# Starting the output projection with the recurrence half of row tiles 2 and 3 in a two-pass hybrid encoder layer

## The diff under test

The output stage begins with the recurrence half of row tiles 2 and 3, in the order in which the eight banks were last used in the input stage. ScalarE copies these eight half sums from PSUM to a new SBUF buffer `part` of 128 x 2 x 2048 fp32, which lies over a piece of `xT`. The recurrence half of tiles 0 and 1 follows in the banks as they come free, then their attention half; tiles 2 and 3 later run their attention half only. VectorE adds `part` to ALPHA times the residual in one more operation for each of the two tiles. The loads move: `woA` waits for the pass's last turn to land; in pass 0 the first three weight blocks of pass 1 wait for the layer norm's constants, and the loads of `xT` for pass 1 wait until VectorE has read `part` of tile 3; two of the residual loads go one place forward.

```diff
# Plan: at the end of each pass, the banks by the step that used them last
+            self.first_out.append(sorted(range(8), key=lambda b: used[b]))
...
+    part = sb("part", [128, 2, D], F32, at=xT_at + 9216)
...
# TensorE
-        def y_part(p, t, cg, rows):
+        def y_part(p, t, cg, rows, first=8, last=7):
             b = (t % 2) * 4 + cg
             for k in rows:
...
-                ins = e.matmul(PS[:, b, :], lhsT=uT[:, k, t * 128:t * 128 + 128], rhs=rhs, start=(k == 8), stop=(k == 7))
-            if rows[-1] == 7:
+                ins = e.matmul(PS[:, b, :], lhsT=uT[:, k, t * 128:t * 128 + 128], rhs=rhs, start=(k == first),
+                               stop=(k == last))
+            if rows[-1] == 15 == last:
+                yp_mm.on(ins)
+                free[b] = (yp_a, 4 * (2 * p + t - 2) + cg + 1)
+            elif rows[-1] == 7:
...
             e.wait_ge(lr_d.sem, NLD * (8 * p + 7))
             e.wait_ge(woB_in.sem, 16 * 8)
+            for b in PL.first_out[p]:
+                bank_wait(b)
+                y_part(p, 2 + b // 4, b % 4, list(range(8, 15)), last=15)
+            e.wait_ge(lr_d.sem, NLD * 8 * (p + 1))
+            for t in (2, 3):
+                for cg in range(4):
+                    y_part(p, t, cg, [15], last=15)
             for t in range(2):
                 for cg in range(4):
                     bank_wait(4 * t + cg)
-                    y_part(p, t, cg, list(range(8, 15)))
-            e.wait_ge(lr_d.sem, NLD * 8 * (p + 1))
-            for t in range(2):
-                for cg in range(4):
-                    y_part(p, t, cg, [15])
+                    y_part(p, t, cg, list(range(8, 16)))
...
                     bank_wait((t % 2) * 4 + cg)
-                    y_part(p, t, cg, list(range(8, 16)) + list(range(8)))
+                    if t < 4:
+                        y_part(p, t, cg, list(range(8)), first=0)
+                    else:
+                        y_part(p, t, cg, list(range(8, 16)) + list(range(8)))
...
# ScalarE, ahead of its sums of squares
+            for t in (2, 3):
+                for cg in range(4):
+                    e.wait_ge(yp_mm.sem, 4 * (2 * p + t - 2) + cg + 1)
+                    yp_a.on(e.copy(out=part[:, t - 2, cg * 512:(cg + 1) * 512], in_=PS[:, (t % 2) * 4 + cg, :]))
...
# VectorE
+                if t in (2, 3):
+                    e.wait_ge(yp_a.sem, 4 * (2 * p + t - 1))
+                    n = yp_d.on(e.scalar_tensor_tensor(out=yy[:, yb, :], in0=yy[:, yb, :], scalar=ALPHA, in1=part[:, t - 2, :],
+                                                       op0=ALU.mult, op1=ALU.add))
+                    e.wait_ge(yp_d.sem, n)
                 for cg in range(ncg):
                     e.wait_ge(y_mm.sem, PL.ym[(p, t, cg)])
-                    part = yy[:, yb, cg * 512:(cg + 1) * 512]
-                    n = yev_d.on(e.scalar_tensor_tensor(out=part, in0=part, scalar=ALPHA, in1=PS[:, (t % 2) * 4 + cg, :],
+                    cols = yy[:, yb, cg * 512:(cg + 1) * 512]
+                    n = yev_d.on(e.scalar_tensor_tensor(out=cols, in0=cols, scalar=1.0 if t in (2, 3) else ALPHA, in1=PS[:, (t % 2) * 4 + cg, :],
...
# GpSimd's DMA queue
             e.wait_ge(lr_d.sem, NLD * (8 * p + 7) + 1)
+            last = PL.un_end[p] - 1
+            e.wait_ge(tr_in[last % RT].sem, 16 * (last // RT + 1))
             for cg in range(4):
...
             if p == 0:
+                e.wait_ge(ln_in.sem, 32)
                 for i in range(3):
                     wload(1, i)
                 e.wait_ge(v_mm.sem, PL.vn[(0, 7)])
                 e.wait_ge(ip_done.sem, PL.ip_end[0])
-                e.wait_ge(ln_in.sem, 32)
+                e.wait_ge(yp_d.sem, 2)
                 for k in range(16):
                     xload(1, k)
...
# SyncE's DMA queue
             e.wait_ge(woA_in[1].sem, 16 * (p + 1))
             xr_load(0)
+            e.wait_ge(woA_in[2].sem, 16 * (p + 1))
+            xr_load(1)
             e.wait_ge(woA_in[3].sem, 16 * (p + 1))
-            xr_load(1)
+            xr_load(2)
             ln_in.on(e.dma_start(out=lng[:], in_=lng_d), 16)
             ln_in.on(e.dma_start(out=lnb[:], in_=lnb_d), 16)
-            xr_load(2)
             xr_load(3)
```

More of the change, by code:

```diff
@@ L151, in __init__ @@
         openb = None
+        self.first_out = []
         def take():
@@ L163, in __init__ @@
             gated = set()
-            for st in STEPS[p]:
+            used = dict.fromkeys(range(8), 0)
+            for at, st in enumerate(STEPS[p]):
                 kind = st[0]
+                if kind == "S":
+                    used[3] = used[4] = at
+                elif kind == "V":
+                    used[6 + self.unit[(p, st[1])] % 2] = at
                 if kind == "ko":
@@ L177, in __init__ @@
                 elif kind == "ipb":
+                    used[openb] = at
                     openb = None
@@ L204, in __init__ @@
                         self.bank[(p,) + st + (gi,)] = take()
+                        used[self.bank[(p,) + st + (gi,)]] = at
                         ngm += 1
@@ L211, in __init__ @@
                         self.bank[(p,) + st] = take()
+                        used[self.bank[(p,) + st]] = at
                         ngm += 1
@@ L509, in build @@
     y_mm = Sig(nc, "outproj_group")
+    yp_mm = Sig(nc, "outproj_recurrence_part")
+    yp_a = Sig(nc, "outproj_part_moved")
+    yp_d = Sig(nc, "outproj_part_added")
     yev_d = Sig(nc, "y_moved")
```

## What the kernel has to compute

```python
z = x @ W_in + b_in
q, k, v, g_attn, x_lru, g_lru = split(z)
o    = band_attention(q, k, v)                  # 16 heads of 64, window of 128 frames
h    = rglru(conv(x_lru))                       # recurrence over time, 1024 channels
u    = concat([o * silu(g_attn), h * silu(g_lru)], axis=-1)     # 1024 + 1024 columns
y    = LayerNorm(alpha * x + u @ W_out) * ln_g + ln_b           # 2048 columns
```

## Where the time went without the edit

| what | before |
|---|---|
| time, median of 3 | 855.62 us |
| the profiled execution: its own time, span of its slowest core (core 4) | 860.57 us, 859.5 us |
| spans of the eight cores | 846.0 to 859.5 us |
| busy over the span: PE, DVE, ACT, POOL | 95%, 67%, 57%, 8% |
| PE in 340 to 420 us (pass 0's output stage): busy, granted clock | 9.95 to 10.00 of each 10 us, 1.00 |
| PE in 722 to 728 us: busy, granted clock | 4.12 of 6.00 us, 1.00 |
| PE in 728 to 740 us: busy, granted clock | 11.47 of 12.00 us, 0.86 |
| DMA engines' busy share in 340 to 400, 400 to 410, 410 to 415, 415 to 420 us | 0.99 to 1.06, 0.75, 0.73, 0.98 |
| last turn of pass 0 (DMA transpose of the probabilities) issued, time to landing | 296.05 us, 3.1 us |
| first group of `woA` in pass 0 issued | 300.76 us |
| VectorE's last wait for the layer norm's constants, pass 0 and pass 1 | 4.86 us to 352.93, 0.65 us to 762.16 |

### Its profile

How to read it: one execution, slowest core, us unless ns; L and a number is a source line. 1 busy time by engine, 2 the same in 40 slices (tenths; PEclk the granted TensorE clock), 3 DMA queues, 4 the chain that set the end, 5 groups by cost and what they waited for, 6 DMA issues and landing times.

```text
span 859.5 us, 15071 instructions; the slowest of 8 cores (846.0 to 859.5 us)
## 1 busy us (share of the span) xinstructions
PE 817.1 (95%) x4648; PEld 433.9 (50%) x4732; DVE 577.4 (67%) x1292; ACT 491.0 (57%) x1104; POOL 72.8 (8%) x141
## 2 busy tenths in 40 slices
PE   5998997899999999999999999999999998999995
PEld 2446443344444444444566765656556665444442
DVE  2127886788898841574740679897989997067565
ACT  0056897688879821122254379999899886022111
POOL 9010010000000010300020000000000000000000
PEclk9999999899999999999999999999999999999998
DMA  9999489688666489999697236756576666886413
GB/s 132 171 169 183 79 125 103 118 136 126 108 101 113 84 146 215 286 207 255 220 193 135 50 66 102 123 90 121 82 116 100 106 92 106 184 343 244 172 56 118
DMA packets 99206, 121.93 MB, mean 142 GB/s; under 512 B 75116, under 2 KB 77676, under 8 KB 93240
## 3 DMA queue, kind: packets, MB, share of 16 engines
q0 software_dynamic: 19728, 60.33, 45.0%
q1 hardware_dynamic: 79240, 60.38, 27.3%
q10 hardware_dynamic: 160, 0.26, 0.1%
HBM read 145.71 MB, written 18.14 MB: 191 GB/s over the span
## 4 chain that ended last, share of the span: by engine, by line
PE 77%; DMA 12%; issue 3%; DVE 3%; ACT 3%; POOL 2%; DVEq 0%; ACTq 0%; SPq 0%; POOLq 0%
PE p_PS L608 43%; PE p_PS L740 23%; DMA s_wv<-wv 6%; DMA s_PTs<-s_P 4%; PE p_PS L621 3%; PE p_PS L730 3%; DMA s_woA<-wouta 3%; PE p_PS L696 2%; PE p_PS L663 1%; POOL s_xT L1320 1%; PE p_PS L752 1%; POOL s_w L1323 1%; POOL s_wb L1327 0%; ACT s_Pe L940 0%; ACT s_gA L884 0%
## 5 line engine op out<-in xcount | busy, mean ns | idle before, releaser
L608 PE MATMUL p_PS<-s_xT,s_wb 128*128 128x512 bf16 (+2 forms) x2382 | 435.6, 337 | 5.0 <-issue 2.3
L608 PEld LDWEIGHTS p_PS<-s_xT,s_wb 128*128 128x128 bf16 x2432 | 234.7, 98 | 180.5 <-issue 8.2
L975 ACT ACTIVATE s_junk<-s_yy,s_lnst 128x2048 bf16<-128x2048 f32 (+1 forms) x17 | 33.2, 1952 | 198.9 <-DVE s_lnst L1304 198.9
L940 ACT ACTIVATE s_Pe<-s_ssc,s_negm 128x193 bf16<-128x193 f32 (+3 forms) x272 | 118.7, 445 | 16.9 <-DVE s_negm L1132 10.3
L740 PE MATMUL p_PS<-s_woB,s_uT 128*128 128x512 bf16 x504 | 119.5, 383 | 2.8 <-ACT s_gA L884 2.4
L740 PE MATMUL p_PS<-s_woA,s_uT 128*128 128x512 bf16 x499 | 117.7, 379 | 2.3 <-DMA s_woA<-wouta 1.6
L1282 DVE SCALAR_TENSOR_TENSOR s_yy<-s_yy,p_PS 128x512 f32<-128x512 f32 x66 | 43.2, 684 | 93.7 <-DMA s_yy<-xp 55.9
L740 PEld LDWEIGHTS p_PS<-s_woB,s_uT 128*128 128x128 bf16 x512 | 50.4, 99 | 63.3 <-issue 4.6
L740 PEld LDWEIGHTS p_PS<-s_woA,s_uT 128*128 128x128 bf16 x512 | 50.0, 98 | 62.2 <-issue 2.1
L1316 POOL DMA_DIRECT2D s_wb<-win x59 | 31.3, 531 | 562.0 <-PE p_PS L608 522.9
L1128 DVE TENSOR_TENSOR s_ssc<-p_PS,s_bias 128x384 f32<-128x384 f32 (+3 forms) x136 | 66.8, 533 | 8.7 <-PE p_PS L696 7.8
(11 more groups left out here) (151 smaller groups left out, 802.4 us busy)
## 6 DMA issues: line engine op xcount, KB each, us to landing
s_wb<-win POOLq DMA_DIRECT2D x59, 512.0 KB, 6.0
s_yy<-xp SPq DMA_DIRECT2D x16, 1024.0 KB, 11.1
yp<-s_yy SPq DMA_DIRECT2D x15, 1024.0 KB, 5.8
s_woA<-wouta POOLq DMA_DIRECT2D x8, 1024.0 KB, 12.8
s_xT<-xt POOLq DMA_DIRECT2D x16, 272.0 KB, 26.9
s_xT<-xt POOLq DMA_DIRECT2D x16, 256.0 KB, 19.9
s_woB<-woutb POOLq DMA_DIRECT2D x8, 512.0 KB, 12.7
s_wv<-wv POOLq DMA_DIRECT2D x2, 1024.0 KB, 31.3
```

Of the source, the lines that this page charges most:

```text
L608: ins = e.matmul(PS[:, b, 0:hi - lo], lhsT=wpart(p, i, k), rhs=xT[:, k, lo:hi], start=(k == 0), stop=(k == 15))
L940: ins = e.activation(out=Pe[:, u % 2, w, 0:nk + 1], in_=ssc[:, u % 2, w, ko_:ko_ + nk + 1], func=AF.Exp, bias=negm[:, u % 2, w:w + 1], acc ...
```

## Timing with the edit

Change in run time: +1.9%.

The changed kernel is slower: the ratio to the kernel before is 1.0194, with a 95% interval of 1.0145 to 1.0243. The forecast was 852.6 us, range 848.5 to 858.0. The profiled execution took 870.34 us.

What follows compares the result with a forecast made beforehand. TensorE was taken to bound both output stages, with its matmul count unchanged. Some 4 to 5.6 us won at the stage starts, less 1 to 2 us lost on late xT loads, gave 852.6 us, range 848.5 to 858.0.

Steps and rivals of the forecast that it cites:

- The gain at the start of the stage: Pass 1's output stage: taking banks in order of last use removes the 2.4 us wait and most of 1.6 us slow clock.
- The wait for `woA` in pass 0: Pass 0's output stage: 64 more matmuls ahead, about 14 us, cover core 4's 1.62 us wait, only on cores that wait.
- fall where VectorE idles: Output stages: two more VectorE passes over 128x2048, about 2.35 us each per pass, were to fall in VectorE's idle time.
- a thin margin: Output stage, row tile 4: its second bank was to be free about 2 us before TensorE wants it.
- 1 to 2 us as lost there on average: Pass 1's xT loads: first issue about 371 us, 43 to 51 us transfer, landing 414 to 422, wanted about 419 to 423.
- the strongest way to the other side: xT loads land at about 428 us on full DMA engines; pass 1 starts some 7 us late, slow clock behind, about 859 us.
- the forecast's gain of some 4 us: Starts of both output stages: idle time and slow clock won, together some 4 to 5.6 us; 4 in the weighing against late loads.

## Looking back

### Why the prediction was wrong

**Main cause.** The changed kernel is 1.9% slower because TensorE meets two new waits, each with a fall of its clock: 7.7 us in every core at the transposes of the recurrence states, and 4.2 to 8.0 us in five of eight cores for the blocks of `xT`, the input of pass 1, at the start of pass 1. The transposes are eight small matmuls that TensorE runs once, in row tile 5 of pass 1's output stage. With the transposes moved to row tile 7 alone, the median core took 853.7 us instead of 863.0; with half of the `xT` blocks loaded early alone, 857.4 us; with both, 849.0 us against 849.9 us before the change. The time with both could not be told from that of the kernel before in the five runs that its ratio rests on (1.0015, interval 0.9959 to 1.0071); in four more of its ten runs a single core was late by 11.6 to 17.2 us, where the kernel before had that once in twelve, and this is not explained.

**The gain at the start of the stage was there, but not whole in every core.** The prediction took 2.4 us of wait for the last used bank and some 1.6 us of slow clock behind it as won, as read in core 4, the slowest. The wait, 2.1 to 2.4 us, stood in all eight cores of the kernel before. The slow clock did not: in five cores the granted clock was 0.86 over the first 12 us of the stage, in the other three 1.00. Both went: pass 1's output stage began without a wait and ran its first 184 matmuls at 0.216 us each, and cores without a wait for `xT`, in the changed kernel and its variants, needed as little as 305.4 to 305.7 us for pass 1's input stage, where the shortest before was 307.6. The wait for `woA` in pass 0 went too; the stage took 111.1 us in every core, after 110.5 to 112.4.

**The step that failed first.** The prediction let the new work of VectorE "fall where VectorE idles" and worked out "that tile 4's second bank is then free about 2 us before TensorE wants it, a thin margin". It stopped there, and the transposes of the states that follow were in no term of its sum. That bank came 0.5 us late, not 2 us early, and in pass 1 the next thing after tile 4 is the transposes of the states, which need tile 4's last two banks. VectorE reached its first full layer norm late: the mean of tile 0 was done 29 us after the output stage began in the kernel before (757.3 - 728.5), and 41 us after (769.7 - 728.5), because the first tiles' attention half now stands behind 14 us more of matmuls. In the kernel before VectorE had tile 4's mean done at 800.5 us, 2 us before TensorE reached the same transposes at 802.5. From there VectorE needs 10 to 10.5 us a tile, and tiles 2 and 3 give it no time to catch up, since TensorE runs their attention half alone in 6.9 us each. The price was in every core: pass 1's output stage grew from 130.6 to 140.0 us on the mean of the eight. Of that 7.7 us are the wait, 1.4 to 2.7 us the slow clock behind it (2.7 in the slowest core: the eight transposes 1.86 us instead of 1.04, the next 176 matmuls 39.84 us instead of 37.99), 0.5 us the late bank; against them stands the slow clock at the start of the stage, which is gone.

**VectorE's two additions are hidden at the transposes, but not for `xT`.** The prediction counted them as falling where VectorE idles. With them left out the wait at the transposes was still 7.3 us, because VectorE then waited for ScalarE's sum of squares and took 10.0 us a tile instead of 10.5. So the additions are not what makes VectorE late there; the order of the stage is. But the loads of `xT` wait for the second addition, and without the additions they were issued 2.3 us earlier.

**The step that was mis-sized: the loads of `xT` come late, "1 to 2 us as lost there on average".** The new buffer `part` lies over a piece of `xT`, so its loads for pass 1 wait until VectorE has read `part`. This mechanism was named, and the first issue fell where it was put: 63.7 us after the stage began in the slowest core, against 63 us forecast. The transfer was too short in the sum. It was taken as 43 to 51 us from the first issue to the last landing, and the kernel before took 50 to 51 us in all its cores; now it took up to 51 us in the three cores that did not wait, 55 to 58 us in four of the others, and 59 us in the slowest (364.2 to 423.3 us), where TensorE wanted the blocks from 411.4. In the slowest core the DMA engines were busy throughout, at a share of 1.03 to 1.07 from 370 to 420 us, so there was no room to catch up. The stop and go cost more than the wait: pass 1's input stage of that core took 316.9 us, 11.5 us more than the shortest of any run (305.4), of which 8.0 us are waits; the clock was 0.53 of full from 420 to 430 us. What the prediction called the strongest way to the other side, about 859 us, was this hole alone. The size is not steady either: with the transposes moved and the loads issued at the same point, six cores waited 1.5 to 4.9 us.

**Clock.** In the slowest core the granted clock was 0.50 from 805 to 815 us, in the later part of the second wait (801.9 to 809.6 us) and behind it: the lower of its two levels, 1.2 instead of 2.4 GHz. The Trainium skill, "TensorE: Matmul & The Clock Gate", Part 1, describes these two levels and says that idle time brings the lower one; this trace agrees, with 0.39 us of matmuls in the first 5 us in which the clock stood at 0.50.

**The two queues.** While `xT` was loading, from 360 to 425 us, GpSimd's queue had 46.0% and SyncE's 46.8% of the 16 DMA engines. The Trainium skill, "DMA: Bandwidth & Descriptors", Queues, rings and completion order, says that each DMA engine takes turns between the queue rows that have work, packet by packet. The near equal shares of busy time are in keeping with that, but do not show the turns: the trace counts 2304 packets of the one queue and 1472 of the other. By that rule a load that is issued late does not get ahead of the stores beside it; no run here tested the order.

**What stays open.** With both holes closed the forecast's gain of some 4 us should show, and the median core shows 0.9. The 1.6 us of slow clock was there to win in five of eight cores only, so 1.0 us on the mean; about 1.2 us are lost to the states' stores, which then stand at the very end, and 0.5 us to the bank wait that is left in pass 1. The rest, under 1 us, was not followed up, nor was ScalarE's copying of the eight half sums left out by itself. Why the transfer of `xT` took 51 us in some cores and up to 59 in others, with issue times only 5 us apart (361.2 to 366.0 us), was not tried either; in the slowest core SyncE's queue moved much the same beside it (10.09 MB in 65 us; 9.95 MB in 65 us around the same loads in the kernel before).

### What to carry to other kernels

Moving work ahead of an engine's first result delays the engines that wait for that result: follow the consumer (here VectorE, 10.5 us a tile with the additions and 10.0 without) tile by tile until it has caught up, and check every instruction that needs its buffers on the way, one-off ones such as a transpose of states above all. Where scratch space lies over a buffer that a later load fills, the load's deadline moves with the last read of the scratch; load what it does not cover first. And compare the lengths of stages over all cores, since the time of the slowest core also holds what happened to one core elsewhere.

### What the runs showed of the hardware

A turn of the probabilities, a DMA transpose that lands in 3.3 to 4.3 us on the median of a core, sometimes takes many times that, at 134 to 139 us in pass 0's input stage: 21.37 us in core 4 of the kernel before, up to 27.93 us in core 1 with the states at row tile 7, and up to 27.9 and 29.0 us in cores 1 and 3 with VectorE's additions left out. These are four of the 48 cores profiled; no turn of the other 44 took over 15 us. In the core with the 27.93 us TensorE waited up to 11.8 us at once, and the granted clock was 0.66 from 150 to 170 us. The four cores began pass 0's output stage at 308.4 to 318.4 us, all others at 296.5 to 302.4 us. In three of the four this made the slowest core of its execution, so a difference of 1% in the time of an eight-core kernel can come from a stage that the change does not touch. The mean of eight cores' spans, or their median, moved much less: the median core of the kernel before lay between 848.7 and 852.1 us over eleven runs whose slowest core lay between 851.3 and 863.2.
